# Hybrid attention trunk: TensorE's products and projections in parts behind the score pieces

## The diff under test

Units are cut into quarters of their matmuls (bq, bk and bv stay whole), and the quarters are spread over the pieces by the piece's width plus 90. Each due product is cut at block borders in the same proportion, and its shares run behind each piece of the job instead of behind the last. The signals at the end of a unit and of a product stay where they were, at the last matmul; the waits stay at the first. `after`, the order of the other engines, now lists a unit behind the piece that has its last quarter.

```diff
+QUARTERS = {"aq": 4, "ak": 4, "ck": 4, "cq": 4, "av": 4, "cv": 4, "az": 4, "bz": 4, "cz": 4, "lat": 4, "kv": 4,
+            "bq": 1, "bk": 1, "bv": 1}
 def spread():
 
+    parts = {}
     after = {}
     heads = []
     for st, hd, s in JOBS:
@@ -104,32 +110,46 @@
             heads.append((st, hd))
     for hk in heads:
         units = UNITS[hk]
+        todo = [(u, k) for u in units for k in range(QUARTERS[u[0]])]
+        upto = [0]
+        for u in units:
+            upto.append(upto[-1] + QUARTERS[u[0]])
         skip = 6 if hk == ("a", 3) else 0
-        slots = [(n, p, w if j[2] >= skip else 0) for n, j in enumerate(JOBS) if (j[0], j[1]) == hk for p, (_, _, w) in enumerate(pieces(j))]
+        slots = [(n, p, w + 90 if j[2] >= skip else 0) for n, j in enumerate(JOBS) if (j[0], j[1]) == hk for p, (_, _, w) in enumerate(pieces(j))]
         total = sum(w for _, _, w in slots)
-        if hk == ("a", 0):
-            total = total * 0.9
-        if hk == ("b", 7):
+        if hk in (("a", 0), ("b", 7)):
             total = total * 0.9
         done = 0
         run = 0.0
         for n, p, w in slots:
             run += w
-            due = min(len(units), int(math.ceil(len(units) * run / total)))
+            last = p == len(pieces(JOBS[n])) - 1
+            due = min(len(todo), int(math.ceil(len(todo) * run / total)))
             if hk == ("a", 0):
-                due = max(due, (4, 7, 9, 11, 13, 15, 16)[min(n, 6)])
+                due = max(due, upto[(4, 7, 9, 11, 13, 15, 16)[min(n, 6)]])
             if hk == ("b", 0):
-                k = n - NA
-                due = (1, 2, 4, 6, 9, 12, 14, 16, 17, 18, 19, 20)[min(k, 11)] if p == len(pieces(JOBS[n])) - 1 else done
+                due = upto[(1, 2, 4, 6, 9, 12, 14, 16, 17, 18, 19, 20)[min(n - NA, 11)]] if last else done
             if (n, p) == slots[-1][:2]:
-                due = len(units)
-            after[(n, p)] = units[done:due]
+                due = len(todo)
+            parts[(n, p)] = todo[done:due]
+            after[(n, p)] = [u for u, k in todo[done:due] if k == QUARTERS[u[0]] - 1]
             done = due
-    return after
-AFTER = spread()
+    return parts, after
+PARTS, AFTER = spread()
+def blocks_of(j):
+    st, hd, s = JOBS[j]
+    return 8 if st == "c" else (tile_of(st, s) + 1) * (2 if st == "a" else 1)
+def share(n, j):
+    ws = [w + 90 for _, _, w in pieces(JOBS[n])]
+    return [blocks_of(j) * sum(ws[:p + 1]) // sum(ws) for p in range(len(ws))]
...
-        def project(u):
+        def project(u, part):
 
             pos = UPOS[u]
             b = 6 + pos % 2
             kind = u[0]
-            if pos >= 2:
-                pe.wait_ge(s_ev.h, s_ev.at(l, ALLU[pos - 2]))
+            parts = QUARTERS[kind]
             ring = ring_key(u)
-            if ring is not None and u[-1] == 0:
-                slot = RING.index(ring) % NRING
-                pe.wait_ge(s_wr[slot].h, s_wr[slot].at(l, ring))
+            if part == 0:
+                if pos >= 2:
+                    pe.wait_ge(s_ev.h, s_ev.at(l, ALLU[pos - 2]))
+                if ring is not None and u[-1] == 0:
+                    slot = RING.index(ring) % NRING
+                    pe.wait_ge(s_wr[slot].h, s_wr[slot].at(l, ring))
             if kind in ("aq", "ak", "ck", "cq"):
                 w = WR[RING.index(ring) % NRING]
                 tb = u[-1]
-                for kc in range(8):
+                for kc in range(2 * part, 2 * part + 2):
                     mm = pe.matmul(PS(b), w[:, kc, :], hT[:, kc, tb * 512:(tb + 1) * 512], start=kc == 0, stop=kc == 7)
...
-            mm.then_inc(s_pj.h, s_pj.mark(l, u))
+                t = 4 * u[1] + part
+                for kc in range(8):
+                    mm = pe.matmul(PS(b)[:, part * 128:(part + 1) * 128], hT[:, kc, t * 128:(t + 1) * 128], w[:, kc, :],
+                                   start=kc == 0, stop=kc == 7)
+            if part == parts - 1:
+                mm.then_inc(s_pj.h, s_pj.mark(l, u))
...
-        def product(n):
+        def product(n, b0, b1):
+            if b0 == b1:
+                return
             st, hd, s = JOBS[n]
             bank = o_bank(n)
-            if bank in o_free and (st == "c" or n % (2 if st == "a" else 4) == 0):
-                fs, fk = o_free[bank]
-                pe.wait_ge(fs.h, fs.at(*fk))
-            pt = PTV(n, 0)
-            pe.wait_ge(s_PT[pb_no(n, 0)].h, s_PT[pb_no(n, 0)].at(l, n, 0))
+            total = blocks_of(n)
+            if b0 == 0:
+                if bank in o_free and (st == "c" or n % (2 if st == "a" else 4) == 0):
+                    fs, fk = o_free[bank]
+                    pe.wait_ge(fs.h, fs.at(*fk))
+                pe.wait_ge(s_PT[pb_no(n, 0)].h, s_PT[pb_no(n, 0)].at(l, n, 0))
             if st == "a":
                 i = tile_of(st, s)
-                if hd == 0:
+                if hd == 0 and b0 == 0:
                     pe.wait_ge(s_ev.h, s_ev.at(l, ("av", i)))
-                for m in range(2):
-                    if m == 1:
-                        pt = PTV(n, 1)
+                for b in range(b0, b1):
+                    m, j = b // (i + 1), b % (i + 1)
+                    if m == 1 and j == 0:
                         pe.wait_ge(s_PT[pb_no(n, 1)].h, s_PT[pb_no(n, 1)].at(l, n, 1))
                     k = 2 * (n % 2) + m
-                    for j in range(i + 1):
-                        mm = pe.matmul(PS(bank)[:, k * 128:(k + 1) * 128], pt[:, j, :],
-                                       v_all[hd // 2][:, j, (hd % 2) * 128:(hd % 2 + 1) * 128], start=j == 0, stop=j == i)
+                    mm = pe.matmul(PS(bank)[:, k * 128:(k + 1) * 128], PTV(n, m)[:, j, :],
+                                   v_all[hd // 2][:, j, (hd % 2) * 128:(hd % 2 + 1) * 128], start=j == 0, stop=j == i)
                 o_free[bank] = (s_O, (l, n // 2))
             elif st == "b":
                 i = tile_of(st, s)
-                if s == 0:
+                if s == 0 and b0 == 0:
                     pe.wait_ge(s_ev.h, s_ev.at(l, ("bv", hd // 2, 3)))
-                for j in range(i + 1):
-                    mm = pe.matmul(PS(bank)[:, (n % 4) * 64:(n % 4 + 1) * 64], pt[:, j, :],
+                for j in range(b0, b1):
+                    mm = pe.matmul(PS(bank)[:, (n % 4) * 64:(n % 4 + 1) * 64], PTV(n, 0)[:, j, :],
                                    vB[hd // 2][:, j, (hd % 2) * 64:(hd % 2 + 1) * 64], start=j == 0, stop=j == i)
                 o_free[bank] = (s_Od, (l, st, hd, s // 4))
...
-            mm.then_inc(s_V.h, s_V.mark(l, n))
+            if b1 == total:
+                mm.then_inc(s_V.h, s_V.mark(l, n))
 
         for u in FIRST:
-            project(u)
+            for k in range(4):
+                project(u, k)
         for n in range(NSLOT):
             np_ = len(pieces(JOBS[n])) if n < NJ else 1
+            taken = {j: 0 for j in DUE.get(n, [])}
             for p in range(np_):
                 if n < NJ:
                     st, hd, s = JOBS[n]
@@ -824,12 +853,13 @@
                             if hd == 0:
                                 pe.wait_ge(s_sk.h, s_sk.at(l, "set"))
                     scores(n, p)
-                if p == np_ - 1:
-                    for j in DUE.get(n, []):
-                        product(j)
+                for j in DUE.get(n, []):
+                    upto = share(n, j)[p] if n < NJ else blocks_of(j)
+                    product(j, taken[j], upto)
+                    taken[j] = upto
                 if n < NJ:
-                    for u in AFTER[(n, p)]:
-                        project(u)
+                    for u, k in PARTS[(n, p)]:
+                        project(u, k)
 
 
     def act_attention(act, l):
```

More of the change, by code:

```diff
@@ L665, in project @@
                 t = u[1]
-                if t == 0:
+                if t == 0 and part == 0:
                     pe.wait_ge(s_wv.h, s_wv.at(l))
-                for kc in range(8):
+                for kc in range(2 * part, 2 * part + 2):
                     mm = pe.matmul(PS(b), hT[:, kc, t * 128:(t + 1) * 128], Wv[:, kc, :], start=kc == 0, stop=kc == 7)
             elif kind in ("az", "bz", "cz"):
-                if u[2] == 0:
+                if u[2] == 0 and part == 0:
                     pe.wait_ge(s_wz.h, s_wz.at(l, u[:2]))
[L673 to L677, removed]
+                t2 = part // 2
+                t = 2 * u[2] + t2
+                for kc in range(4 * (part % 2), 4 * (part % 2) + 4):
+                    mm = pe.matmul(PS(b)[:, t2 * 256:(t2 + 1) * 256], hT[:, kc, t * 128:(t + 1) * 128], Wz[:, kc, :],
+                                   start=kc == 0, stop=kc == 7)
             elif kind == "lat":
                 t = u[1]
-                if t == 0:
+                if t == 0 and part == 0:
                     pe.wait_ge(s_wl.h, s_wl.at(l))
-                for kc in range(8):
+                for kc in range(2 * part, 2 * part + 2):
```

(22 more changed lines are left out.)

## What the kernel has to compute

```python
h = rms_norm(x, norm_pre[l])
u = h @ w_in[l]        # q, k, v and z of a, b, c; latents of b; gates g
# a: 4 heads, two softmax maps each, value width 128, T5 bias, all causal keys
s = einsum('bqhmd,bkhmd->bhmqk', qb, kf) * scale
pm = softmax(where(rel >= 0, s + bias, NEG)); w = pm[:, :, 0] - lam * pm[:, :, 1]
oa = rms_norm(einsum('bhqk,bkhe->bqhe', w, v), da_subln[l]) * (1.0 - lam_init)
# b: 8 heads from latents (q rank 256, kv rank 128), 64 + 32 rotary, all causal keys
qm = rms_norm(b_q, mla_q_norm[l]) @ mla_w_qb[l]; kvm = rms_norm(b_kv, mla_kv_norm[l]) @ mla_w_kvb[l]
s = (einsum(qn, kn) + einsum(qr, kr)) * scale; ob = einsum(softmax(s), v_m)
# c: 8 heads, window of 128, sinks, T5 bias
y = g0 * ((oa*silu(a_z)) @ w_br_a[l]) + g1 * ((ob*silu(b_z)) @ w_br_b[l]) + g2 * ((oc*silu(c_z)) @ w_br_c[l])
x = x + rms_norm(y @ w_out[l], norm_post[l])
x = x + sigmoid(x @ w_ple_gate[l]) * (p[l] @ w_ple_proj[l])
```

## The kernel as it stood

| | |
|---|---|
| median of 3 runs | 2712.2 us (2689.3 to 2716.98) |
| profiled execution, span of its slowest core | 2699.8 us (cores 2678.1 to 2699.8) |
| mean granted TensorE clock, core 1 | 0.902 |
| busy PE, DVE, ACT, POOL | 2200.9, 1342.5, 1350.6, 1081.2 us |
| scores matmuls (L753) | 395.5 us busy, 139.7 us idle before them |
| VectorE's pass over the pieces (L1065) | 988 ns mean over its 512 larger ones, 472.2 us idle before them |
| attention of layer one and two | about 140 to 990 us and 1490 to 2290 us of the span |

### Its profile

The page is one execution under the profiler, slowest core; times in us unless marked ns, Lnnn a source line. Parts: engine busy times, 40 slices in busy tenths (PEclk is TensorE's granted clock), DMA queues, the critical chain, the costliest instruction groups (busy, mean ns, idle before and its releaser), DMA issues.

```text
span 2699.8 us, 50778 instructions; the slowest of 8 cores (2678.1 to 2699.8 us)
## 1 busy us (share of the span) xinstructions
PE 2200.9 (82%) x15114; PEld 1154.6 (43%) x15114; DVE 1342.5 (50%) x3010; ACT 1350.6 (50%) x2942; POOL 1081.2 (40%) x1930
## 2 busy tenths in 40 slices
PE   0689968867769979998869998777777797999998
PEld 0244625544446334443323554345454532444343
DVE  2345635656754552223562565464777456222255
ACT  3256745667766632223434676555777665222233
POOL 3133623555344014543660644236444510455343
PEclk9899987869789889999989999877878888999999
DMA  9748946779997964663964786575898696467245
GB/s 206 114 73 121 138 94 106 131 119 152 170 155 96 154 101 51 68 73 100 178 154 66 110 138 106 98 134 90 150 169 157 117 158 121 53 73 84 65 128 146
DMA packets 970948, 318.52 MB, mean 118 GB/s; under 512 B 925580, under 2 KB 954680, under 8 KB 970296
## 3 DMA queue, kind: packets, MB, share of 16 engines
q1 hardware_dynamic: 828432, 264.52, 52.5%
q0 software_dynamic: 140672, 49.16, 17.3%
q10 hardware_dynamic: 1576, 1.59, 0.3%
HBM read 137.81 MB, written 25.18 MB: 60 GB/s over the span
## 4 chain that ended last, share of the span: by engine, by line
PE 55%; SPq 11%; issue 8%; DMA 7%; DVE 7%; POOL 6%; ACT 5%; POOLq 0%; DVEq 0%; ACTq 0%
PE ps L589 12%; SPq L1608 7%; PE ps L663 6%; DMA arena<-arena 6%; PE ps L596 6%; PE ps L753 5%; PE ps L676 4%; PE ps L784 4%; DVE arena L1065 3%; PE ps L635 3%; PE ps L608 3%; PE ps L757 2%; PE ps L669 2%; PE ps L732 2%; SPq L1719 1%
## 5 line engine op out<-in xcount | busy, mean ns | idle before, releaser
L1065 DVE TENSOR_SCALAR_CACHE_REDUCE arena<-ps 128x1024 f32<-128x1024 f32 (+7 forms) x512 | 498.5, 988 | 472.2 <-PE ps L757 220.4
L753 PE MATMUL ps<-arena 96*128 96x512 bf16 (+7 forms) x1280 | 395.5, 384 | 139.7 <-DVE arena L1065 130.0
L917 ACT ACTIVATE arena<-arena 128x1152 bf16<-128x1152 f32 (+15 forms) x256 | 306.3, 1197 | 145.5 <-DMA arena<-arena 84.7
L589 PE MATMUL ps<-arena 128*128 128x512 bf16 x1536 | 365.9, 381 | 14.7 <-SPq L561 14.7
L911 ACT ACTIVATE arena<-arena 128x1152 bf16<-128x1152 f32 (+15 forms) x256 | 306.2, 1200 | 104.9 <-DVE arena L1065 96.0
L1244 DVE SCALAR_TENSOR_TENSOR arena<-arena,ps 128x512 f32<-128x512 f32 x192 | 132.1, 688 | 383.8 <-ACT arena L968 380.7
L968 ACT ACTIVATE arena<-ps 128x512 f32<-128x512 f32 x192 | 114.6, 597 | 414.6 <-PE ps L596 414.6
L1065 DVE TENSOR_SCALAR_CACHE_REDUCE arena<-ps,arena 128x128 f32<-128x128 f32 (+7 forms) x256 | 208.3, 817 | 157.7 <-PE ps L757 83.0
L1393 POOL TENSOR_TENSOR arena<-arena 128x512 f32<-128x512 f32 x96 | 121.8, 1269 | 308.7 <-ACT arena L856 308.6
L663 PE MATMUL ps<-arena 128*128 128x512 bf16 x832 | 205.2, 395 | 40.0 <-SPq L561 25.0
L676 PE MATMUL ps<-arena 128*128 128x256 bf16 x1536 | 200.0, 289 | 45.3 <-DMA arena<-w_in 23.5
(11 more groups left out here) (186 smaller groups left out, 3634.0 us busy)
## 6 DMA issues: line engine op xcount, KB each, us to landing
arena<-w_in POOLq DMA_DIRECT2D x68, 256.0 KB, 5.8
arena<-x SPq DMA_DIRECT2D x32, 512.0 KB, 10.4
arena<-arena SPq DMA_TRANSPOSE x716, 3.8
x_scr<-arena SPq DMA_DIRECT2D x16, 512.0 KB, 3.4
arena<-x_scr SPq DMA_DIRECT2D x16, 512.0 KB, 5.3
out<-arena SPq DMA_DIRECT2D x16, 512.0 KB, 4.0
u_scr<-arena SPq DMA_DIRECT2D x14, 512.0 KB, 3.3
arena<-u_scr SPq DMA_DIRECT2D x14, 512.0 KB, 5.6
```

The source lines that it names most:

```text
L589: pe.matmul(PS(pg), WG[wb][:, kc, br, :], hT[:, kc, tb * 512:(tb + 1) * 512], start=kc == 0, stop=kc == 7)
L753: mm = pe.matmul(ps[:, 0:b - a], q, kr[hd % 2][p0:p0 + K, a:b], start=True, stop=True)
L917: act.activation(out=PB[slot4(n)][:, 0:N], in_=SB[s_slots(n)[0]][:, 0:N], func=AF.Exp, scale=-1.0, bias=mn[:, 4 * (n % 4) + last:4 * (n % ...
L1065: dve.tensor_scalar(out=buf[:, c0:c0 + w], in0=PSP((pair + 2 * p) % 4)[:, 0:w], scalar1=0.0, scalar2=start, op0=ALU.add, op1=ALU.min, accu ...
```

## On the chip

The kernel now needs 3.7% more time.

The changed kernel took 2797.92 us (median of 4 runs, 2796.79 to 2799.22) against 2702.9 us for the kernel before (median of 4, 2689.3 to 2716.98): ratio 1.0367, 95% interval 1.0318 to 1.0416. It is 95 us slower.

The account below looks back on a forecast made before the run. It took TensorE and VectorE waiting on each other to bound the first mixer, and transposing transfers the second. Sum: 2712 - 40 - 10 = 2662 us; predicted 2665 us, range 2610 to 2715.

Parts of the forecast that it names:

- The limit as told: Attention, about 850 us per layer: first mixer, TensorE and VectorE wait on each other; second, transposing transfers limit, share 0.98.
- Half of VectorE's starvation goes and 600 us become 560: Low-DMA part of first mixer and start of second, both layers: TensorE busy rises to about 82%, 40 us less.
- The 10 us gained from the waits of the 16 latent units: TensorE's waits for ScalarE's evictions of latent units (21.6 us in 200) shrink as quarters leave more time: 10 us.
- That most of mixer b and mixer c give nothing: Rest of the second mixer, about 200 us per layer, and the third, with one piece per job: no gain.
- The strongest way to the other side: Where transfers are full, early products wait for transposed probabilities ahead of scores: about 2735 us; slower by over 1%: 0.1.
- The last line, 2665 us: Whole kernel: the final predicted time, 2665 us, range 2610 to 2715, given after a sum of 2662 us.

## Afterwards

### Why the prediction was wrong

The main cause of the loss is a dependency that the change met by moving work earlier. In the first mixer (a) two PSUM banks hold the products of pairs of jobs, and the first product of a pair may start only when VectorE has merged the pair two before. VectorE does that after its last piece of the previous job. Behind the last piece of its own job the product found this done: this mixer's products waited 1.6 us for the merge. The change starts it behind the first piece, where it waited 80.7 us for the merge, with the next scores queued behind it. With the first product of each pair behind the first piece in the kernel before, and nothing cut, it was 2.06% slower (2750.76 against 2692.75 us) and the wait 45.3 us; with that product one piece later in the changed kernel, and the cuts kept, 2.2% came back (ratio 1.0367 to 1.0145) and the wait was 15.7 us. That is 55 to 60 of the 95 us. The rest is the other half of the change, the quarters of the projection units: with them alone the kernel took 2733.38 us, 41 us more than the kernel before beside it, and how they cost that is shown only in part, as told below.

Step by step:

- The limit as told, TensorE and VectorE waiting on each other over the score pairs in mixer a and the transfers in mixer b: read rightly as far as it went. With the merge wait mostly out, the second and fourth heads of mixer a in the changed kernel took 309 us together (155.7 + 153.4) against 330 us before, so the aim was sound there.
- Half of VectorE's starvation goes and 600 us become 560: this is the step that failed. VectorE's idle time before scores rose, 629.9 to 711.1 us, and mixer a grew by 81 us (805.3 to 886.4). The step assumed that a product in shares could run whenever its piece came up, and never asked which wait sits at the product's head. The order in the code showed it: the merge at the end of the job before, scores only two pieces ahead. The 40 us themselves were not half of anything read: by the wait of 57.2 us in 200, half of the starvation in 600 us would be 86 us.
- The 10 us gained from the waits of the 16 latent units (mixer b's inputs, computed during the third head of mixer a): wrong in sign. TensorE's wait for their evictions went from 40.9 to 47.7 us, and their head from 248.9 to 289.5 us over both layers. With the quarters alone it took 279.6 us, and with uncut units merely listed where their last quarter would be, 270.3 us. A unit that ends later, and more often in a group of three in one job (three such jobs instead of one), lengthens the chain of eviction, scaling and transposing transfer. That uncut units in the new places made the whole kernel about 1.5% slower (2734.54 and 2735.68 us, against 2694.38 to 2703.95) shows that the table alone can cost as much as the quarters did (2733.38 against 2692.75 us). But quarters that end in the old places took 2735.84 us too, with that head back at 252.9 us and mixer b longer: the ends account for the head, not for the whole 41 us.
- That most of mixer b and mixer c give nothing: c held (209.1 and 208.7 us). b lost 14 us (682.3 to 696.3), which the sum had at zero. It comes with the units: by the medians of the cores b lost 9 us with only the units cut and nothing with only the products cut. With quarters ended in the old places b lost 25 us, and the reason is not settled.
- The strongest way to the other side, named as 2735 us: right that a product starting behind an earlier piece would wait ahead of the next scores. It looked for that in mixer b, at the transposed probabilities; there TensorE's products waited 36.9 us for transfers over the whole span, 19.4 before. The large wait was in mixer a, on the bank, and the kernel took 2797.92 us and not 2735.
- The last line, 2665 us, stands 3 us off the sum of 2662, with no reason given.

### What to carry to other kernels

On an engine that runs in order, cutting work finer moves its first wait earlier. Before starting a part sooner, list every wait at its head (the bank it writes, the buffer it reads) and the instruction that releases each, and count how far ahead of that the new place stands; keep the parts that meet an unfinished release where they were. When a table also sets the order of other engines, rounding by parts changes when whole units end and how they bunch: compare that table before and after by itself, most of all for units that go through a chain with two buffers. Parts need like weights too: here a unit left whole counted as one part and a cut one as four, and that alone moved whole units up to seven pieces forward.

### What the runs showed of the hardware beyond what was expected

The granted TensorE clock went down in the kernels whose products start early, although TensorE counted as busier. In the fourth head of mixer a in layer one the kernel before had 0.76 and 64.52 us busy of 84, the changed kernel 0.62 and 75.32 us busy of 88, for the same 463 matmuls. These are means between the two levels, 1.2 and 2.4 GHz.

```profile
438.00:522.00 84.00, 64.52 (x463) 37.91 (x464) 53.97 (x137) 49.37 (x104) 36.36 (x95) 0.76 0.78 134
```

```profile
471.00:559.00 88.00, 75.32 (x463) 38.08 (x461) 54.76 (x137) 48.92 (x105) 37.07 (x93) 0.62 0.73 130
```

Over the eight cores and both layers this head had 0.76 to 0.81 before and 0.61 to 0.73 in the changed kernel. With only the products cut it had 0.56 to 0.62; with nothing cut and only the first product of each pair early, 0.62 to 0.78; with only the units cut, 0.77 to 0.85; in the changed kernel with that product one piece later, 0.62 to 0.88.

The Trainium skill, TensorE: Matmul & The Clock Gate, section "What's actually happening", describes the lower level as what an array that is not kept busy gets. The two rows agree with that only if busy is taken as work done per time, the same matmuls in 88 us instead of 84; by the share of busy time in the profile, 77% before and 86% after, they would not. A busy share that rises can mean slower matmuls.

That bears on the whole loss. TensorE's idle time before scores and before mixer a's products was 143.0 us before and 140.0 after, so in this sum the new wait only took the place of an old one; what grew was TensorE's busy time, by 51.9 us for the same 15114 matmuls. How much of this is the lower clock, and how much is overlap that matmuls lose when scores and products alternate, the runs do not separate: by the medians of the cores it was 2192.8 us before and 2246.0 changed, and still 2217.5 in the changed kernel with the first products one piece later, whose total is that of the kernel with only the units cut (2201.4).
